# Moving splits and mask rows of an eight-core encoder kernel to earlier stages, and reworking the ends of its two norms

## The chip, the cores and the metric

The kernel runs on the eight NeuronCores of one Trainium2 chip, each core on its own, with no exchange between them. The metric is the device time of the slowest core, in microseconds (us), as a median of several runs. In a profile PE is TensorE, DVE is VectorE, ACT is ScalarE, POOL is GpSimd and SP is SyncE, whose queue issues nearly all DMAs.

## The reference

Two layers over 2048 tokens of width 1024, with 16 learned meta tokens ahead of them. Layer 0 mixes by latent attention, layer 1 by a gated short convolution; each is followed by a layer norm.

```python
proj = h @ w_in                                   # c_q 384, c_kv 256, k_rope 32, z 1024
q = (rms_norm(c_q, q_norm_g) @ w_uq)              # 16 heads, 64 + 32 roped
c_kv = rms_norm(c_kv, kv_norm_g)
k_nope, v = c_kv @ w_uk, c_kv @ w_uv
s = (qn . k_nope + qr . k_rope) * scale           # masked by chunks of 64 frames
o = softmax(s) @ v
h = layer_norm(ALPHA * h + (o * silu(z)) @ w_o)
b, c, u, z = split(h @ conv_w_in, 4)
h = layer_norm(ALPHA * h + (b * conv3(c * u) * silu(z)) @ conv_w_out)
```

The norms take the mean and the variance over the 1024 columns; the answer is in float32.

## The kernel before

Each core owns two blocks of 128 tokens (with two tokens of halo ahead of each, so OC = 260 columns) and computes the latents of all 2064 keys itself. Every large product is made in three passes of float32r: an operand is split into a rounded part (hi) and the rest (lo), and `split_matmul` (lines 58 to 60) adds hi·hi, hi·lo and lo·hi. So each operand costs a copy that rounds, mostly on ScalarE, and a subtraction, mostly on VectorE, for weights also both on GpSimd (`round_hi`, line 76, adds a zero that is repeated). The subtraction of two SBUF tensors and that of a PSUM tensor and an SBUF tensor are both in use.

There are three stages, each a block of its own, so that all engines meet at its end.

**Project** (`stage_project`). 28 tiles of 512 KB come over SP's queue into three buffers: 17 of key inputs (K), 11 of the core's own weights (W, three for the queries and eight for the gate z). Each tile is rounded on ScalarE (`hi`, line 284) and its rest made on VectorE (`lo`, line 423) ahead of its products. The orders of the engines are written out as strings (lines 90 to 92). VectorE's letter C is `inverse_of_cq` (the steps of `inverse_root`, lines 459 to 462), N the three scalings of line 502. GpSimd centres the rope tables, scales the latents, and at its end splits the first q and k weights (lines 263 to 268). SP writes latents and gates back to memory.

**Attend** (`stage_attend`). 16 heads with 8 score chunks each. The order of every engine is a string (lines 564 to 584) that was planned by hand or by a tool: for TensorE q, k and v are the projections of queries, keys and values, S a score chunk, T the transposes of its weights, V the product with the values, w the spreading of the softmax weights, and h, a, x, y, z, o, u, r the path of the four halo rows. T, q, k, v, w and the halo letters share three PSUM banks in turn (`POOLED`, `bank_free`), so each waits for the reader of the bank three items back. ScalarE has E (exponential), H and U (roundings), O; VectorE M (maxima), L and U (rests), O (outputs, with the fold of line 1256), w (`normalise`), b (`units_apart`: three instructions of two columns) and c (`unit_weights`). GpSimd begins with a zeroing of v[:,0] (line 827) and of q_lo's mask rows, turns the first query (line 834), splits the first value weights, rounds the key mask rows twice and the query mask rows four times (lines 851 to 857), and then splits weights as they come. In its tail (`POOL_TAIL`) G is a gate, L a split of latents and X a `uv_low`, the rest of one half of the value weights.

**Mix** (`stage_mix`). 8 tiles of output weights, 32 of convolution weights and 8 of its output weights, 512 KB each, five raw and three split buffers. The first tile is split here by quarters, in turn with the attention output (`FIRST_PARTS`), all roundings on ScalarE and all rests on VectorE. The first two convolution tiles run together, k by k, as the norm of layer 0 gives its blocks; 40 products that are thrown away (`keep_clock`) stand ahead of them. Each norm ends so:

```python
for part in pairs[2:]:                            # GpSimd, line 1470
    tensor_tensor(of[:, part], of[:, part], d_mean, subtract)
for part in pairs[:2]:                            # VectorE, line 1660, then r from the variance
    tensor_tensor(of[:, part], of[:, part], d_mean, subtract)
```

ScalarE makes the root by Ln and Exp (lines 1515 and 1517) while VectorE shifts; VectorE refines it in three steps (lines 1665 to 1667) and scales the eight column blocks (line 1671); ScalarE adds the gain's offset. ScalarE's functions need their table loaded (ACT_TABLE_LOAD in a profile); the loads are placed automatically where a function is first used.

## Time and profile before

| | |
|---|---|
| median of 3 runs | 616.16 us (615.72 to 616.94) |
| the profiled execution | 616.92 us |
| its spans, core by core | 610.4, 615.4, 611.1, 613.4, 611.0, 611.8, 609.5, 613.0 us |
| core shown | core 1, span 615.4 us, mean granted TensorE clock 0.970 |
| TensorE busy | 573.9 us (93%) |
| VectorE, ScalarE, GpSimd busy | 466.9 (76%), 387.9 (63%), 181.9 us (30%) |
| project, attend, mix begin near | 0, 116, 440 us |

Times in the rows are microseconds from the start of the span unless they say ns.
### The profile page before, as it was taken

The page shows a single profiled execution, that of the slowest core. Times are in us where ns is not written, and L with a number is a line of the kernel's source. Part 1 is how long each engine was busy: PE and PEld are TensorE (multiplying, and loading weights), DVE is VectorE, ACT ScalarE, POOL GpSimd, SP SyncE. Part 2 cuts the span into 40 slices and gives each one's busy share as a digit, 9 for nine tenths or more (in the row PEclk, how much of TensorE's full clock was granted, in tenths as well). Part 3 has the DMA queues.
Part 4 walks back from the last instruction along what each step waited for, and adds up shares of the span by engine and source line. Part 5 has one row for each costly group of instructions (what it writes and reads, how often), then busy time and mean ns, then how long its engine had stood idle before and what let it go on. Part 6 is the DMA issues. An engine that isn't in the chain of part 4 may idle for free. (4 is left out here: it accounts for less than half of the span.)

```text
span 615.4 us, 14016 instructions; the slowest of 8 cores (609.5 to 615.4 us)
## 1 busy us (share of the span) xinstructions
PE 573.9 (93%) x4179; PEld 541.7 (88%) x4179; DVE 466.9 (76%) x882; ACT 387.9 (63%) x896; POOL 181.9 (30%) x194
## 2 busy tenths in 40 slices
PE   6899988799999999999999999998799899999992
PEld 5899988699999999999899997797598799999991
DVE  3667577468888899988999866888579576766775
ACT  4376745457877798877887765795544554444334
POOL 5216161373340123202223271367016200000042
PEclk8899998989999999999999999999899799999996
DMA  7767755301100100000010201222385066556502
GB/s 201 180 183 216 208 139 170 85 14 36 53 23 2 31 23 10 28 2 14 15 52 11 87 11 61 101 91 63 140 267 159 1 201 186 185 178 188 162 1 69
DMA packets 23913, 59.16 MB, mean 96 GB/s; under 512 B 3296, under 2 KB 11520, under 8 KB 23296
## 3 DMA queue, kind: packets, MB, share of 16 engines
q1 hardware_dynamic: 23408, 57.67, 31.5%
q8 instruction: 37, 0.61, 0.4%
q10 hardware_dynamic: 432, 0.59, 0.4%
q14 instruction: 36, 0.29, 0.2%
HBM read 53.91 MB, written 4.34 MB: 95 GB/s over the span
## 5 line engine op out<-in xcount | busy, mean ns | idle before, releaser
L929 ACT ACTIVATE room<-b_ring,neg_max 128x384 f32<-128x384 f32 (+2 forms) x128 | 74.1, 582 | 11.4 <-DVE neg_max L1221 10.2
L58 PE MATMUL m_banks<-m_h_hi,m_w_hi 128*128 128x260 f32 x256 | 73.6, 288 | 3.1 <-DVE m_h_lo L1649 3.1
L60 PE MATMUL m_banks<-m_h_hi,m_w_lo 128*128 128x260 f32 x256 | 73.4, 287 | 0.0
L59 PE MATMUL m_banks<-m_h_lo,m_w_hi 128*128 128x260 f32 x256 | 73.4, 287 | 0.0
L1218 DVE TENSOR_REDUCE b_cmax<-b_ring 128x1 f32<-128x384 f32 (+2 forms) x128 | 69.5, 553 | 4.8 <-PE b_ring L60 3.9
L1094 PE MATMUL b_pool<-identity,room 128*128 128x128 f32 (+1 forms) x416 | 64.4, 274 | 2.7 <-DVE o L1308 1.6
L423 DVE TENSOR_TENSOR p_tile_lo<-room,p_tile_hi 128x1024 fp32r<-128x1024 f32 (+2 forms) x30 | 37.7, 1261 | 27.6 <-ACT p_tile_hi L284 26.9
L1243 DVE TENSOR_TENSOR b_pt_lo<-b_pool,b_pt_hi 128x384 fp32r<-128x384 f32 x96 | 52.0, 552 | 7.3 <-ACT b_pt_hi L940 6.3
L1094 PEld LDWEIGHTS b_pool<-identity,room 128*128 128x128 f32 (+1 forms) x416 | 48.8, 137 | 9.5 <-issue 5.4
L940 ACT ACTIVATE b_pt_hi<-b_pool 128x384 fp32r<-128x384 f32 x96 | 45.9, 490 | 15.9 <-PE b_pool L1094 14.9
L834 POOL TENSOR_TENSOR spare<-spare,b_q_sines 32x260 f32<-32x260 f32 x16 | 11.8, 736 | 142.9 <-DVE spare L1231 142.6
L58 PEld LDWEIGHTS m_banks<-m_h_hi,m_w_hi 128*128 128x128 f32 x256 | 49.3, 193 | 3.4 <-issue 3.2
L957 ACT ACTIVATE k_hi<-b_pool 64x416 fp32r<-64x416 f32 (+1 forms) x80 | 40.7, 509 | 16.1 <-PE b_pool L60 14.7
L284 ACT ACTIVATE p_tile_hi<-room 128x1024 fp32r<-128x1024 f32 (+2 forms) x30 | 29.2, 979 | 33.7 <-PE p_banks L60 33.6
L60 PEld LDWEIGHTS m_banks<-m_h_hi,m_w_lo 128*128 128x128 f32 x256 | 49.4, 193 | 0.0
L59 PEld LDWEIGHTS m_banks<-m_h_lo,m_w_hi 128*128 128x128 f32 x256 | 49.3, 193 | 0.0
L1238 DVE TENSOR_TENSOR k_lo<-b_pool,k_hi 64x416 fp32r<-64x416 f32 (+1 forms) x80 | 46.6, 583 | 3.4 <-ACT k_hi L957 1.7
L58 PE MATMUL b_ring<-k_hi,b_q_hi 128*128 128x384 f32 (+2 forms) x128 | 48.5, 379 | 0.7 <-ACT room L929 0.6
L58 PE MATMUL p_banks<-p_wkv_hi,p_tile_hi 128*128 128x288 f32 (+1 forms) x136 | 41.9, 308 | 6.6 <-DVE p_wkv_lo L428 3.4
L1632 DVE TENSOR_TENSOR m_w_lo<-first_mix_raw,m_w_hi 128x1024 fp32r<-128x1024 f32 x29 | 36.0, 1245 | 15.0 <-ACT m_w_hi L1485 14.9
L1485 ACT ACTIVATE m_w_hi<-first_mix_raw 128x1024 fp32r<-128x1024 f32 x29 | 30.4, 1056 | 26.8 <-PE m_banks L60 26.8
L60 PE MATMUL b_ring<-k_hi,b_q_lo 128*128 128x384 f32 (+2 forms) x128 | 43.4, 339 | 0.0
(322 smaller groups left out, 1907.7 us busy)
## 6 DMA issues: line engine op xcount, KB each, us to landing
first_mix_raw<-w_mix SPq DMA_DIRECT2D x30, 512.0 KB, 4.3
m_raw<-w_mix SPq DMA_DIRECT2D x18, 512.0 KB, 4.5
room<-x_keys SPq DMA_DIRECT2D x14, 512.0 KB, 4.5
room<-w_own SPq DMA_DIRECT2D x11, 512.0 KB, 4.6
spare<-w_uq SPq DMA_DIRECT2D x16, 192.0 KB, 2.4
halo_latents_raw<-latents SPq DMA_DIRECT2D x5, 384.0 KB, 3.3
latents<-p_kv SPq DMA_DIRECT2D x3, 512.0 KB, 6.5
spare<-w_kv SPq DMA_DIRECT2D x4, 288.0 KB, 6.8
```

Source lines behind the costliest of these rows:

```text
L58: nc.tensor.matmul(out, w_hi, x_hi, start=start, stop=False)
L59: nc.tensor.matmul(out, w_hi, x_lo, start=False, stop=False)
L60: return nc.tensor.matmul(out, w_lo, x_hi, start=False, stop=stop)
L423: nc.vector.tensor_tensor(t_lo[:, i % SPLIT1, cols], raw[:, i % RAW1, cols], t_hi[:, i % SPLIT1, cols].bitcast(F32), ALU.subtract).then_in ...
L929: nc.scalar.activation(p[:, at:at + w], ring[:, n % RING, 0:w], ACT.Exp, bias=own.nmax[:, u, h:h + 1], accum_out=own.csum[:, u, h, x:x + 1 ...
L940: nc.scalar.activation(to, of, ACT.Copy).then_inc(pt_hi_done, 1)
L957: nc.scalar.activation(to, of, ACT.Copy).then_inc(up_hi, 1)
L1094: last = nc.tensor.transpose(bank[0:keys, c * P:c * P + P], p[:, at + c0:at + c0 + keys], ident[:, :])
L1218: nc.vector.tensor_reduce(cmax[:, unit % 2, x:x + 1], ring[:, n % RING, 0:w], AX, ALU.max).then_inc(m_step, 1)
L1238: nc.vector.tensor_tensor(to, of, hi.bitcast(F32), ALU.subtract).then_inc(up_split, 1)
L1243: nc.vector.tensor_tensor(to, of, hi.bitcast(F32), ALU.subtract).then_inc(pt_split, 1)
L1632: nc.vector.tensor_tensor(w_lo[:, w % SPLIT4], raw[w % RAW4], w_hi[:, w % SPLIT4].bitcast(F32), ALU.subtract).then_inc(w_split, 1)
```

## The change

In the project stage SP asks for the key mask rows and the first value weights behind tile 21, and GpSimd rounds the mask rows twice behind the first q and k splits. At the start of the attend stage GpSimd splits those value weights first and turns the first query; the zeroing of v[:,0] and the query mask rows come behind. The meta block of the values becomes the last part of each group instead of the first. ScalarE runs a one-column Exp ahead of its order. In the tail of the stage ScalarE rounds the first output weight tile (letter t) and GpSimd makes its rest (letter T), into tiles of their own. The written orders of all engines are new throughout; the start of TensorE's goes from `qkkvvkvkkvSSSSqv` to `qkkkvvvvkvkSSSqS`, and only the ends of the orders are shown below. In the mix stage the first parts no longer hold weights, the first two are rounded on VectorE; the fifth raw tile is asked for without a wait. In both norms TensorE makes y less its mean for the last four column blocks in PSUM, by the identity and by a matrix of -1/128, in place of GpSimd; VectorE does the second of its two shifts between the scales of blocks 1 and 2. A one-column Ln stands behind the last convolution product of ScalarE, and the thrown-away products go from 40 to 12. The query's scratch column tile becomes a part of `ang`, with a wait for both sines.

```diff
...
+        with ExitStack() as over:
+            marks_raw = over.enter_context(nc.sbuf_tensor("p_marks_raw", [P, T], F32))[MARKED, :]
...
+                if i == TILES_X + 4:
+                    sp.wait_ge(kv_made, KB)
+                    sp.dma_start(marks_raw, ins["k_marks"]).then_inc(own.late_in, 16)
+                    sp.dma_start(own.first_values_raw, ins["w_uv"][0]).then_inc(own.late_in, 16)
...
+            pool.wait_ge(own.late_in, 32)
+            for e in range(2):
+                round_hi(nc, own.k_hi[MARKED, e], marks_raw, own.zero[MARKED, 0:1]).then_inc(set_, 1)
+            pool.wait_ge(set_, 15)
+            nc.gpsimd.memset(own.warm[:, :], 1.0)
...
+                dve.wait_ge(sined, 2)
...
-    return [0] if j == 0 else [2 * j - 1, 2 * j]
+    return [0] if j == VPARTS - 1 else [2 * j + 1, 2 * j + 2]
...
-    "TkhTSakwxSTSTkxVTSwSVkxxTxVkSSTSVTVTSTSTSyVyVwTVTzTSySTTVVSTSTSyVTVTzVTTSTVTVTSywVTVzTVToVVuuwr"
+    "vSkwhTSakVTxkSxSTSTkxwVTxTVxkSSTSTVVySTTTVVyVTSTSzSTTSVwVSTSTTVVyTSVzTSyTSVTTyVTwVTzTVVoTVuVuwr"
...
-    "HeHyEyvEHOHeEHeyHHEOEHvHwyHEeHOHEHHEHOHyEHEEHoOHbpOwuu"
+    "HHeHEEyvHEHOEEHHvtEOHHEHeywHEOHEyEHEeHHyOEHHEHoOpHbuwOu"
...
-    "mUcmmmLOMMUMLLOLLMLyMywMLOLzLMMyLLOMLMLyMiLLzOLMLLLOLyMbwLzLOLpcOwgf"
+    "MwcLmmLOMmULLMyOLMLLMyMMLLOzMMLLwOLLMLMyLMzOLMyLMLLyOiLwbLzLOpLcOwgf"
...
-    "GGGGLLXLLLLGXGGG"
+    "GGGLLXLLGLLXGTGGG"
...
+            sp.dma_start(q_marks, ins["q_marks"]).then_inc(marks_in, 16)
+            sp.dma_start(own.qr[MARKED, :], ins["halo_marks"]).then_inc(marks_in, 16)
-                if kind in own.w_hi and i == 0:
+                if i == 0:
-                if (kind, i) == ("v", 0):
-                    sp.dma_start(k_marks, ins["k_marks"]).then_inc(marks_in, 16)
-                    sp.dma_start(q_marks, ins["q_marks"]).then_inc(marks_in, 16)
-                    sp.dma_start(own.qr[MARKED, :], ins["halo_marks"]).then_inc(marks_in, 16)
...
-                else:
+                elif letter != "T":
...
-            nc.gpsimd.tensor_tensor(v[:, 0].rearrange("p h d -> p (h d)"), none, none, ALU.add).then_inc(set_, 1)
-            pool.wait_ge(set_, 1)
-            nc.gpsimd.memset(q_lo[MARKED].bitcast(F32), 0.0).then_inc(marked, 1)
-            pool.wait_ge(marked, 1)
+            def split_weights(n, raw):
+                kind = WEIGHTS[n][0]
+                round_hi(nc, w_hi[kind][:, :], raw, zero[:, 0:1]).then_inc(w_hi_done, 1)
+                pool.wait_ge(w_hi_done, n + 1)
+                nc.gpsimd.tensor_tensor(w_lo[kind][:, :], raw, w_hi[kind][:, :].bitcast(F32), ALU.subtract).then_inc(w_split, 1)
+                pool.wait_ge(w_split, n + 1)
-            turned_q = 0
+            split_weights(2, own.first_values_raw)
+            turn(0)
+            nc.gpsimd.tensor_tensor(v[:, 0].rearrange("p h d -> p (h d)"), none, none, ALU.add).then_inc(set_, 1)
+            pool.wait_ge(set_, 1)
+            nc.gpsimd.memset(q_lo[MARKED].bitcast(F32), 0.0).then_inc(marked, 1)
+            pool.wait_ge(marks_in, 32)
+            for e in range(QSLOTS):
+                round_hi(nc, q_hi[MARKED, e], q_marks, zero[MARKED, 0:1]).then_inc(marked, 1)
+            pool.wait_ge(marked, 1 + QSLOTS)
+
+            turned_q = 1
-                if n < len(own.w_hi):
+                if i == 0:
-                pool.wait_ge(w_in[kind], 16 * (i if kind in own.w_hi else i + 1))
-                if i:
-                    pool.wait_ge(up_made, last_up(kind, i - 1) + 1)
-                round_hi(nc, w_hi[kind][:, :], w_raw[kind][:, :], zero[:, 0:1]).then_inc(w_hi_done, 1)
-                pool.wait_ge(w_hi_done, n + 1)
-                nc.gpsimd.tensor_tensor(w_lo[kind][:, :], w_raw[kind][:, :], w_hi[kind][:, :].bitcast(F32), ALU.subtract).then_inc(w_split, 1)
-                pool.wait_ge(w_split, n + 1)
-                if n == 2:
-                    pool.wait_ge(marks_in, 48)
-                    for e in range(2):
-                        round_hi(nc, own.k_hi[MARKED, e], k_marks, zero[MARKED, 0:1]).then_inc(marked, 1)
-                    for e in range(QSLOTS):
-                        round_hi(nc, q_hi[MARKED, e], q_marks, zero[MARKED, 0:1]).then_inc(marked, 1)
-                    pool.wait_ge(marked, 3 + QSLOTS)
+                pool.wait_ge(w_in[kind], 16 * i)
+                pool.wait_ge(up_made, last_up(kind, i - 1) + 1)
+                split_weights(n, w_raw[kind][:, :])
...
+            def first_mix_low(_):
+                pool.wait_ge(l_split, parts_split(len(L_PARTS)))
+                pool.wait_ge(w_hi_done, len(WEIGHTS) + 1)
+                nc.gpsimd.tensor_tensor(own.mix_lo0[:, :], own.mix_raw[:, 0:KD * P], own.mix_hi0[:, :].bitcast(F32), ALU.subtract).then_inc(w_split, 1)
+
-                {"L": split_latents, "G": gate, "X": uv_low}[letter](n)
+                {"L": split_latents, "G": gate, "X": uv_low, "T": first_mix_low}[letter](n)
...
-                        act.wait_ge(set_, 1)
+                        if c == VPARTS - 1:
+                            act.wait_ge(set_, 1)
...
+            def first_mix_hi(_):
+                act.wait_ge(own.mix_in[0], 16)
+                nc.scalar.activation(own.mix_hi0[:, :], own.mix_raw[:, 0:KD * P], ACT.Copy).then_inc(w_hi_done, 1)
+
+            nc.scalar.activation(own.warm[:, :], own.warm[:, :], ACT.Exp)
-                 "y": halo_hi, "o": scale_ol, "p": ol_hi, "b": exp_weights, "u": copy_halo_rows, "v": uv_hi, "w": repeat_weights}[letter](n)
+                 "y": halo_hi, "o": scale_ol, "p": ol_hi, "b": exp_weights, "u": copy_halo_rows, "v": uv_hi, "w": repeat_weights, "t": first_mix_hi}[letter](n)
...
+        SHIFT_BANKS = [[4, 5, 0, 1], [0, 1, 2, 3]]
+        less_mean = lambda layer, m: banks[:, SHIFT_BANKS[layer][m - KD // 2], 0:cols_of(layer)]
-        first_weights = [(w_hi[:, 0, of], w_lo[:, 0, of], raw[0][:, of]) for of in (slice(2 * n * P, 2 * n * P + 2 * P) for n in range(KD // 2))]
+        hi_of = lambda w: w_hi[:, (w - 1) % SPLIT4] if w else own.mix_hi0
+        lo_of = lambda w: w_lo[:, (w - 1) % SPLIT4] if w else own.mix_lo0
-        FIRST_PARTS = [halos] + [part for n in range(KD // 2) for part in (first_weights[n], quarters[n])]
-        FIRST_NEEDS = {2 * n: 2 * n + 3 for n in range(KD // 2)}
+        FIRST_PARTS = [halos] + quarters
+        FIRST_NEEDS = {2 * n: n + 2 for n in range(KD // 2)}
...
-                if w == RAW4:
-                    sp.wait_ge(first_split, len(FIRST_PARTS))
-                elif w > RAW4:
+                if w > RAW4:
...
-                pool.wait_ge(d_copied, 2 * layer + 2)
-                pool.wait_ge(centred, len(SHIFTS) * (layer + 1))
-                pool.wait_ge(squared, len(SHIFTS) * (layer + 1))
-                pool.wait_ge(meant, layer + 1)
-                for part in pairs[2:]:
-                    nc.gpsimd.tensor_tensor(of[:, part], of[:, part], spread_out(d_mean[:, 0:n], 2), ALU.subtract).then_inc(shifted, 1)
...
-            act.wait_ge(w_in[0], 16)
-            for to, _, of in FIRST_PARTS:
+            for to, _, of in FIRST_PARTS[2:]:
...
+                            act.wait_ge(set_, 3)
+                            nc.scalar.activation(warm[:, :], means[:, 0:1], ACT.Ln)
...
+                    for m in range(KD // 2, KD):
+                        nc.tensor.matmul(less_mean(layer, m), own.ident[:, :], y_of(layer)[:, m], start=True, stop=False)
+                    pe.wait_ge(set_, 3)
+                    pe.wait_ge(d_copied, 2 * layer + 2)
+                    for m in range(KD // 2, KD):
+                        nc.tensor.matmul(less_mean(layer, m), minus[:, :], d_mean[:, 0:n], start=False, stop=True).then_inc(shifted, 1)
...
-                    keep_clock(nc, bank(w)[:, 0:OC], g_hi[:, 0, 0:P], g_hi[:, 0, :], 40)
+                    keep_clock(nc, bank(w)[:, 0:OC], g_hi[:, 0, 0:P], g_hi[:, 0, :], 12)
...
-                for part in pairs[:2]:
-                    steps[0] += 1
-                    nc.vector.tensor_tensor(of[:, part], of[:, part], spread_out(d_mean[:, 0:n], 2), ALU.subtract).then_inc(dve_step, 1)
+
+                def shift(part):
+                    then(nc.vector.tensor_tensor(of[:, part], of[:, part], spread_out(d_mean[:, 0:n], 2), ALU.subtract))
+
+                shift(pairs[0])
+                    if m == 2:
+                        shift(pairs[1])
-                        dve.wait_ge(shifted, 2 * layer + (m - KD // 2) // 2 + 1)
-                    nc.vector.scalar_tensor_tensor(of[:, m], of[:, m], ln[:, layer, 0, m:m + 1], r, ALU.mult, ALU.mult).then_inc(scaled, 1)
+                        dve.wait_ge(shifted, KD // 2 * layer + m - KD // 2 + 1)
+                    nc.vector.scalar_tensor_tensor(of[:, m], less_mean(layer, m) if m >= KD // 2 else of[:, m], ln[:, layer, 0, m:m + 1], r, ALU.mult, ALU.mult).then_inc(scaled, 1)
...
+            for hi, _, of in FIRST_PARTS[:2]:
+                then(nc.vector.tensor_copy(hi, of))
-                dve.wait_ge(first_hi_done, n + 1)
+                if n >= 2:
+                    dve.wait_ge(first_hi_done, n - 1)
...
+            own.mix_hi0 = sb(last, "first_mix_hi", [P, KD * P], F32R)
...
+                own.mix_lo0 = sb(over, "first_mix_lo", [P, KD * P], F32R)
+            with ExitStack() as over:
...
-                own.zero = sb(queries, "zero", [P, 1])
+                own.zero, own.warm = sb(queries, "zero", [P, 1]), sb(queries, "warm", [P, 1])
-                own.first_in = queries.enter_context(nc.semaphore("first_weights_in"))
+                own.first_in, own.late_in = (queries.enter_context(nc.semaphore(n)) for n in ("first_weights_in", "marks_and_values_in"))
+                own.first_values_raw = own.spare[:, T:T + WEIGHT_WIDTH["v"]]
```

## Rows read from the trace of the kernel before

**Rows 1.** Windows of the profile by stage: length, each engine's busy time (instructions), granted clock, DMA

```profile
220.00:260.00 40.00, 39.94 (x286) 38.19 (x285) 36.87 (x81) 33.69 (x92) 11.60 (x14) 1.00 0.08 23
...
481.00:489.00 8.00, 8.00 (x47) 7.97 (x47) 3.94 (x7) 5.06 (x13) 3.11 (x4) 0.65 0.00 0
```

**Rows 2.** Line 1256's median, then timeline: start, length, engine, line, tiles, [idle before <- releaser]

```profile
L1256 DVE TENSOR_TENSOR o<-spare x16: 283/290/1307, 173.7 to 434.8; 64x128 f32<-64x128 f32 x16
...
173.40 0.74 POOL L834 TENSOR_TENSOR spare<-spare,b_q_sines 32x260 f32<-32x260 f32 x1 [9.33 <-DVE spare L1231]
...
173.69 0.60 DVE L1256 TENSOR_TENSOR o<-spare 64x128 f32<-64x128 f32 x1
...
424.13 2.38 POOL L910 TENSOR_TENSOR uv_lo<-first_mix_raw,uv_hi 128x1024 fp32r<-128x1024 f32 x1
...
424.42 2.11 DVE L1287 TENSOR_TENSOR b_e<-neg_max 128x2 f32<-128x2 f32 x1
```

**Rows 3.** Timeline of GpSimd: last split of the projection, and the mask rows' roundings

```profile
93.69 0.73 POOL L267 TENSOR_TENSOR wk_lo<-spare,wk_hi 128x256 fp32r<-128x256 f32 x1
...
122.71 7.21 POOL L76 TENSOR_TENSOR k_hi<-room,zero 32x2064 fp32r<-32x2064 f32 x2 [0.20 <-POOL b_wv_lo L849]
```

**Rows 4.** DMA issues: target<-source, queue, count, KB each, us to landing

```profile
room<-k_marks SPq DMA_DIRECT2D x1, 258.0 KB, 4.1
```

**Rows 5.** Timeline of VectorE in the projection

```profile
94.30 0.43 DVE L461 SCALAR_TENSOR_TENSOR spare<-spare 128x260 f32<-128x260 f32 x1 [0.47 <-DVE spare L460]
...
95.44 1.23 DVE L423 TENSOR_TENSOR p_tile_lo<-room,p_tile_hi 128x1024 fp32r<-128x1024 f32 x1 [0.17 <-DVE spare L462]
...
97.37 1.28 DVE L502 SCALAR_TENSOR_TENSOR spare<-spare,p_gq 128x260 f32<-128x260 f32 x3
```

**Rows 6.** Timeline of TensorE, projection and border into attention

```profile
96.92 0.36 PE L58 MATMUL p_banks<-p_xo_hi,p_tile_hi 128*128 128x260 f32 x1 [1.82 <-DVE p_tile_lo L423]
...
101.75 0.37 PE L58 MATMUL p_banks<-p_xo_hi,p_tile_hi 128*128 128x260 f32 x1
...
122.76 0.28 PE L58 MATMUL b_pool<-b_wv_hi,lat_hi 128*16 128x256 f32 x1 [2.81 <-POOL b_wv_lo L849]
...
124.06 0.36 PE L58 MATMUL b_pool<-b_wv_hi,lat_hi 128*128 128x256 f32 x1 [0.45 <-DVE k_lo L1238]
```

**Rows 7.** Waits: engine, line <- whom, us in total, times, longest

```profile
ACT p_tile_hi L284 <- PE p_banks L60: 33.6, 22, 5.2
```

**Rows 8.** Timeline of ScalarE and VectorE, start of attention

```profile
119.75 1.28 ACT L957 ACT_TABLE_LOAD   x1 [4.39 <-POOL spare L834]
...
121.57 1.22 DVE L1238 TENSOR_TENSOR b_q_lo<-spare,b_q_hi 96x260 fp32r<-96x260 f32 x1 [2.92 <-ACT b_q_hi L957]
```

**Rows 9.** Timeline of ScalarE, TensorE and VectorE, start of the mix stage

```profile
440.29 1.28 ACT L1525 ACT_TABLE_LOAD   x1 [2.59 <-PEq L642]
...
447.55 0.36 PE L58 MATMUL m_banks<-m_g_hi,m_w_hi 128*128 128x260 f32 x1 [0.19 <-DVE m_w_lo L1632]
...
449.80 0.43 DVE L1682 SCALAR_TENSOR_TENSOR m_y<-m_x,m_banks 128x260 f32<-128x260 f32 x1 [1.26 <-DMA m_taps<-taps]
```

**Rows 10.** Timeline of TensorE, GpSimd, ScalarE and VectorE, norm of layer 0

```profile
470.92 1.04 PE L1568 MATMUL m_banks<-m_sq,m_means 128*128 128x260 f32 x4
...
473.49 3.50 POOL L1471 TENSOR_TENSOR m_y<-m_y,m_d_mean 128x520 f32<-128x520 f32 x2 [3.23 <-ACT m_d_mean L1512]
...
474.09 0.42 ACT L1517 ACTIVATE m_rt<-m_rt 128x260 f32<-128x260 f32 x1
...
475.74 1.53 DVE L1665 TENSOR_TENSOR m_tmp<-m_rt 128x260 f32<-128x260 f32 x1
...
480.64 0.56 PE L58 MATMUL m_banks<-m_h_hi,m_w_hi 128*128 128x260 f32 x1 [3.06 <-DVE m_h_lo L1649]
```

**Rows 11.** Timeline of ScalarE and VectorE, norm of layer 1

```profile
604.00 1.28 ACT L1515 ACT_TABLE_LOAD   x1 [0.40 <-DVE m_var L1657]
...
606.32 1.27 DVE L1665 TENSOR_TENSOR m_tmp<-m_rt 128x256 f32<-128x256 f32 x1
```

More of the change, by code:

```diff
@@ L116, in stage_project @@
         cq = free[:, 0:KQ * OC].rearrange("p (k t) -> p k t", t=OC)
-        qms, qrt, qtmp = (free[:, (KQ + n) * OC:(KQ + n + 1) * OC] for n in range(3))
+        qms, qrt = (free[:, (KQ + n) * OC:(KQ + n + 1) * OC] for n in range(2))
+        qtmp = ang[:, 0:OC]
         EARLY_Z = KD - 2
@@ L580 @@
-    "mUcmmmLOMMUMLLOLLMLyMywMLOLzLMMyLLOMLMLyMiLLzOLMLLLOLyMbwLzLOLpcOwgf"
+    "RUUUUUUUUUUMMMRUMMMUULRLMMLULUMMMUMURMLLLMLLMUUURLMOLULMUOLMUMURMLMMLLMOMLMLMUUMUMULLOMLMUUULMUUULMLMUOLMULMULRMLMLMLOUU"
+    "LRMMLLLMMMLLOMUULMLOLMUUMULLMOLLMMULROLLMLMUOLMLMUURLMLMLMMLMUULUOLMMUMUULLMULMUOUMUMLMUMULMMURLMLMMMOLLUUMLROLLMULLMLMO"
+    "LUMULMURMLLMMLULOMUMUMLLORMMLLMLMMUORLLMMLLMLUMLOUUMURLOLMLMLLMUOUUbULMMULMUcLLMUMLOMMUwLMLUwOMUwLMMULUwUMMLaULUMbmLMmLU"
+    "MwcLmmLOMmULLMyOLMLLMyMMLLOzMMLLwOLLMLMyLMzOLMyLMLLyOiLwbLzLOpLcOwgf"
@@ L605 @@
 WEIGHT_WIDTH = {"q": KQ * P, "k": KKV * P, "v": KKV * GH * VH}
-assert WEIGHTS[:2] == [("q", 0), ("k", 0)]
+assert WEIGHTS[:3] == [("q", 0), ("k", 0), ("v", 0)]
 WEIGHT_FIRST = {w: next(u for u in UPS if u[:2] == w) for w in WEIGHTS}
@@ L692, in stage_attend @@
         uk_raw = own.spare[:, 0:PAIRS * KVL].rearrange("p (i c) -> p i c", c=KVL)
-        k_marks, q_marks = (own.room[MARKED, n * T:n * T + w] for n, w in ((0, T), (1, OC)))
+        q_marks = own.room[MARKED, 0:OC]
         cell = lambda b: (b - 1) // 2 if b else NB // 2
@@ L761, in up_views @@
             blocks = v_blocks(c)
-            rows = META if c == 0 else P
+            rows = META if c == VPARTS - 1 else P
             made = bank[0:rows, 0:len(blocks) * GH * VH].rearrange("p (b h d) -> p b h d", h=GH, d=VH)
@@ L1051, in score @@
                 if n == 0:
-                    pe.wait_ge(marked, 3 + QSLOTS)
+                    pe.wait_ge(marked, 1 + QSLOTS)
                 at = h % QSLOTS
@@ L1444, in _ @@
             nc.gpsimd.memset(half_means[:, :], 2.0 / D).then_inc(set_, 1)
+            nc.gpsimd.memset(minus[:, :], -1.0 / P).then_inc(set_, 1)
             adds = [0]
@@ L1614, in _ @@
                     for at in tiles:
-                        last = split_matmul(nc, bank(at)[:, 0:n], w_hi[:, at % SPLIT4, cols], w_lo[:, at % SPLIT4, cols], hi[:, k], lo[:, k], k == 0, k == KD - 1)
+                        last = split_matmul(nc, bank(at)[:, 0:n], hi_of(at)[:, cols], lo_of(at)[:, cols], hi[:, k], lo[:, k], k == 0, k == KD - 1)
                         if k == KD - 1:
```

24 lines of the change are left out of this document (11 added, 13 removed).

## The prediction

> **What bounds the kernel now.** I read the windows by stage first. The long middle is held by TensorE: from 220 to 260 us it is busy for 39.94 of 40 us [rows 1]. A wait taken away ahead of this stretch therefore moves all that follows, and a wait put ahead of it does so too. The reader should look for the places where TensorE stands still: inside the projection, at the border into attention, near the end of attention, at the border into the last stage, and at the two norms. The timelines of those places give the terms below. The granted clock is read in the same rows: between 481 and 489 us this core, the slowest of eight, had 0.65 of it, a mix of the 1.2 and 2.4 GHz levels [rows 1].
>
> I then looked at who ends each wait. One pattern decides this case. A VectorE instruction that reads two tensors from SBUF waits while a GpSimd instruction is running, to its end. The fold at line 1256 takes 0.29 us by its median and 0.60 us where it starts 0.29 us into a GpSimd sum of 32 partitions (173.69 against 173.40) [rows 2]. The minimum of two columns at line 1287, a few tenths of a microsecond of work, took 2.11 us: it began 0.29 us after a 2.38 us GpSimd split, and both ended at about 426.5 [rows 2]. So it is no sharing: the loser stands still. Where VectorE reads one operand from PSUM, I see no such stretching.
>
> **Part 1, the key mask rows in the projection.** Their two roundings take 7.21 us of GpSimd, 3.6 us each [rows 3]. In the kernel before they run beside VectorE work that reads PSUM, so they hold nobody. The change puts them behind the first q and k splits, whose last one ends at 93.69 + 0.73 = 94.42 [rows 3]. The inputs are there by then: the marks and the value weights are asked for beside projection tile 21, some 20 us earlier, and the marks took 4.1 us to land [rows 4]. What is then due on VectorE is the two steps of lines 461 and 462, the split of the next tile, three scalings and the split of the tile behind it, all with two SBUF tensors ([rows 5] has three of them). Step by step: line 461 runs 94.30 to 94.73; the first rounding takes the place and holds it to 98.33; line 462, of the same size, runs to 98.76; the second rounding, already waiting, holds it to 102.37; the tile split (1.23, ready at 95.44 before) ends at 103.60. TensorE waited for exactly that split: it started at 96.92 [rows 6]. It would start at 103.85: **6.9 us later**, and nothing between there and the border gives it back. That is the largest term. The bounds: if VectorE wins each race, its split runs on time, the three scalings and the next split (1.28 us from 97.37, and 1.23 as before) wait for both roundings instead, and that split ends about 106.4 where TensorE began on it at 101.75 [rows 6], so 4.7 us at least; if the clock also falls after the long idle, up to 1.7 us more on a core that did not lose it here before. Below that only "no lock" is left, a rival.
>
> The Trainium skill (page "SBUF — State Buffer", section "SBUF: two separate sides") says that GpSimd and VectorE share a port pair as an exclusive lock for a whole instruction and "the loser fully blocks". [...] By it the sum is the one given; without it the 6.9 us would be nought.
>
> The two new transfers (258 and 256 KB) stand ahead of tile 22 in SP's queue. ScalarE's tile splits waited 33.6 us in all for TensorE, in 22 waits [rows 7], not for transfers, so I cost them at nothing; uncovered they cost at most the 4.1 us of the marks. The Trainium skill (same page, section "Door 1: The DMA port swizzle") says that 32 partitions reach only part of the SBUF ports, which would lengthen that transfer and still leave it under the cover.
>
> **Part 2, the border into attention.** Before, TensorE did q and two k parts, then waited 2.81 us for the value weights and 0.45 us for a bank; the first full value block began at 124.06 [rows 6]. After, the weights' split (GpSimd 2.5 us) fills the time in which VectorE rotates q, so the turn of q ends as before. ScalarE then starts at 119.75 with the rounding instead of the 1.28 us table load [rows 8]: 1.28 us earlier. VectorE's q_lo would start at 120.25 but GpSimd's zeroing of v[:,0] now runs there, to about 121.3, so it ends near 121.9 (before 121.57 + 1.22 = 122.79) [rows 8]; the first k part is free at 123.1 and the value block starts at 123.2. TensorE has by then one k part (1.15 us) more and the meta block (0.7 us) less behind it: (124.06 - 123.2) + 1.15 - 0.7 = **1.3 us earlier**. Bounds 0.5 (another lock hit) and 3.0 (the half-clock stretch at 124.8 to 128.2 goes too, 1.7 us). The q mask rows and the halo marks keep their cover: the first score stands behind eleven projections.
>
> **Part 3, the first output weights split inside attention.** Added: a ScalarE copy of 1024 columns and a GpSimd subtraction of 1024 columns, the kind that took 2.38 us [rows 2], directly behind the second half of the value-weight split of the same kind. GpSimd's tail has time for it. But VectorE's three small two-tensor steps of letter b fall there. Before, they met one such split (2.11 us). Now the letter is behind w, so the weighting and TensorE's bank are free, but it can meet both: the rest of one (1.1) and the whole of the other (2.4), 3.5 us against 2.1: **1.4 us later**, and what follows b (a split that a value product needs) is late by it. Bounds -2 (b slips past both) and +4 (both in full and a half-clock stretch). The rewritten orders elsewhere I take as nothing, since TensorE is full there.
>
> At the border, before, ScalarE loaded a table from 440.29 [rows 9] and then split weights and inputs by turns; output tile 1 began at 447.55 [rows 9]. After, VectorE does the halo and the first quarter alone beside the table load: two copies and two subtractions, about 1.8 us from 440.3, TensorE starts at 442.3; the other quarters come every 0.6 us; tile 1's split ends at 445.4 and it starts at 445.6: **1.95 us earlier**. What is late next is output tile 3: its split stands behind a VectorE step that waited for a transfer to 449.80 [rows 9] and ends about 451.4, when TensorE arrives; I take 0.15 off: **1.8 us**. Bounds 1.2 and 2.0.
>
> **Part 4, the norm of layer 0.** Before, GpSimd's two shifts held the pair from 473.49 to 476.99, and r*r ran to 475.74 + 1.53 = 477.27 instead of 0.43 us; the root had been ready at 474.51 [rows 10]. After, with GpSimd out: one shift (0.6, half the 1.23 of a 1024 split) ends at 474.0, r*r 474.6 to 475.05, 2.2 us sooner. The second shift now stands between scales 1 and 2 and gives 0.7 back: **1.5 us**. The eight single-precision products that replace GpSimd's (some 0.5 us each: two of that kind took 1.04 [rows 10]) end near 476.8, ahead of need, and fill TensorE together with 12 warming products instead of 40. Its idle ahead of 480.64 was 3.06 us [rows 10] and would be about 1. This core had 0.65 of its clock in the 8 us behind it [rows 1], which costs 0.35 x 8 = 2.8 us, and a little ahead of it, some 3 in all; I take half of that back, **1.7 us**, bounds 0 and 3.
>
> **Part 5, the norm of layer 1.** The load of 1.28 us at 604.00 goes [rows 11], so the root is ready at 604.94 instead of 606.22; r*r takes 0.43 instead of 1.27 [rows 11]. The chain is 2.15 us sooner at its end; the second shift gives 0.7 back; the eight scales take what they took: **1.45 us**. Bounds 0.2 (a second load returns ahead of the exponential) and 2.
>
> **Sum.** Against this execution (616.92 us, its slowest span 615.4): + 6.9 - 1.3 + 1.4 - 1.8 - 1.5 - 1.7 - 1.45 = + 0.55, so 617.5. It stood 0.76 above the median of 616.16; I take that off: **616.7 us**. A difference of 0.2%, 1.2 us, is about what a measurement of this kernel can tell from no change, and this is inside it.
>
> **Rivals.** *The mask rows hold nobody* (a one-tensor GpSimd rounding of 32 partitions leaves VectorE alone): 616.7 - 6.9 = 609.8. For it: no row shows this very form against a two-tensor VectorE step. Against: the 32-partition sum did block [rows 2]. Chance 0.17. *The lesser hit*: VectorE wins the first race or the tail lets b through: 616.7 - 2.2 - 1.4 = 613.1. For it: gaps of 0.1 us decide. Against: a waiting GpSimd got its turn after each VectorE step in the norm [rows 10]. Chance 0.15. *Slower*: the end of attention, where b meets both splits in full and TensorE, standing still, falls to 1.2 GHz for a stretch: 616.7 + 2.6 + 1.0 = 620.3. It decides from the point where b is reached within 1 us of the first split's start. For it: TensorE stood still there before and the clock fell. Against: w now leads b. Chance 0.19. *It does not do what it says*: the early Ln table lacks Exp, or early Exp is loaded again; then 1.3 is missing, 618.0. Against: one load served both at 604.00 [rows 11]. Chance 0.04.
>
> **How the numbers follow.** My forecast has 0.45, with a range of its own of 615 to 619: 0.25 inside 0.2%, 0.14 slower, 0.06 faster. Faster: 0.17 + 0.15 + 0.06 = 0.38. Same: 0.25 + 0.02 = 0.27. Slower: 0.14 + 0.19 + 0.02 = 0.35. The range reaches from the first rival's 609.8, cut to 610.3, to 620.8; it leaves out the lower half of the first rival and the worst tails.
>
> **What would show it.** Right: in the projection a tile_lo, or the inverse root ahead of it, of over 3 us; TensorE idle of some 8 us near 95; no table load ahead of the first q_hi; output tile 1 some 2 us after less border; r*r at 0.43 in both norms; no load in the last norm. Wrong: TensorE idle near 96 still about 1.8 us with the roundings beside it, or letter b at 0.3 us.

## The result, and the profile after

The changed kernel has a median of 618.6 us (19 runs; the kernel before beside it 616.16). The ratio is 1.004, with a 95% interval of 1.0022 to 1.0058: slower by 0.4%, or 2.4 us. The ratios leave out executions in which one half of the cores ran over 1% longer at a lower clock. A second set of runs gave 1.0032 (0.9991 to 1.0074), which alone could not be told from no change. The forecast of 616.7 us said "hardly any change"; the time lies inside the range and inside the main case's own 615 to 619, but on the slower side.

In the profiled execution (625.32 us) cores 0 and 1 ran for 158 us at a granted clock of 0.81 (27 to 185 us); 15 of its 19 executions had no core with a mean clock under 0.95. I therefore read core 2. The views are the list of cores, then the timelines of the places of [rows 3 to 11].

```profile
core 0: 623.1 us, clock 0.936
core 1: 621.9 us, clock 0.940
core 2: 612.4 us, clock 0.982
...
core 6: 614.5 us, clock 0.984
core 7: 612.2 us, clock 0.981
```

The timelines of GpSimd, VectorE and TensorE in the projection (start, length, engine, line, operation, idle time before it):

```profile
93.77 7.39 POOL L76 TENSOR_TENSOR k_hi<-p_marks_raw,zero 32x2064 fp32r<-32x2064 f32 x2 [0.20 <-POOL wk_lo L274]
...
93.96 3.72 DVE L474 SCALAR_TENSOR_TENSOR spare<-p_ang,spare 128x260 f32<-128x260 f32 x1
97.86 4.39 DVE L435 TENSOR_TENSOR p_tile_lo<-room,p_tile_hi 128x1024 fp32r<-128x1024 f32 x1 [0.17 <-DVE spare L474]
...
102.50 0.56 PE L58 MATMUL p_banks<-p_xo_hi,p_tile_hi 128*128 128x260 f32 x1 [8.22 <-DVE p_tile_lo L435]
```

The inverse root's last step began 0.19 us after the first rounding and took 3.72 us; the tile's split took 4.39 instead of 1.23. They are those of [rows 5], and TensorE's idle of 8.22 us stands against the 1.82 of [rows 6]. Its first product then takes 0.56 us instead of 0.36: the granted clock was 0.50, the 1.2 GHz level, from 98.4 to 108.7 us.

The border into attention, the same way:

```profile
122.99 1.28 ACT L1056 ACT_TABLE_LOAD   x1 [0.80 <-PEq L97]
...
126.59 1.47 POOL L852 TENSOR_TENSOR b_v<-zero 128x768 fp32r<-128x768 f32 x1
...
127.06 1.28 DVE L1261 TENSOR_TENSOR b_q_lo<-spare,b_q_hi 96x260 fp32r<-96x260 f32 x1 [1.57 <-ACT b_q_hi L975]
...
129.61 0.36 PE L58 MATMUL b_pool<-b_wv_hi,lat_hi 128*128 128x256 f32 x1 [1.70 <-DVE k_lo L1261]
```

The table load now lies ahead of the first rounding, beside TensorE's first projection, and one wait of 1.70 us stands in the place of 2.81 + 0.45 [rows 6]. The new order also puts more work ahead of the first score. Here are TensorE's windows from the first query projection to that score, core 1 of the kernel before and then core 2 of the kernel after (length, busy, instructions, granted clock, DMA):

```profile
116.34:133.29 16.95, 13.69 (x81) 0.90 0.22 52
```

```profile
123.18:138.97 15.79, 14.09 (x99) 1.00 0.13 36
```

The 18 products more are two full value groups (1.41 us each) less the meta block (0.7 us): 2.1 us of work that stood behind the first score before.

Then something that no row of before had shown. Near 364 us GpSimd splits the transposed key weights, and VectorE's fold (line 1256 of before, median 0.29 us [rows 2]) falls into it:

```profile
362.94 4.57 POOL L892 TENSOR_TENSOR b_v<-spare,b_v 128x2048 fp32r<-128x2048 f32 x1
...
364.24 3.42 DVE L1279 TENSOR_TENSOR o<-spare 64x128 f32<-64x128 f32 x1
...
369.00 0.36 PE L58 MATMUL b_pool<-b_wv_hi,lat_hi 128*128 128x256 f32 x1 [2.81 <-DVE b_v L1261]
```

The fold waited from 364.24 to the end of the subtraction at 367.5; TensorE stood still for 2.81 us in what I had called a full stretch. The tail of attention, first a wait of TensorE in the kernel before, then the kernel after:

```profile
427.62 0.63 PE L1094 MATMUL b_pool<-identity,room 128*128 128x128 f32 x4 [1.59 <-DVE o L1308]
```

```profile
428.29 2.43 POOL L922 TENSOR_TENSOR uv_lo<-first_mix_raw,uv_hi 128x1024 fp32r<-128x1024 f32 x1
...
432.08 2.38 POOL L927 TENSOR_TENSOR first_mix_lo<-first_mix_raw,first_mix_hi 128x1024 fp32r<-128x1024 f32 x1
...
429.23 0.54 DVE L1331 TENSOR_TENSOR o<-o,b_pool 128x384 f32<-128x384 f32 x1
429.69 1.05 DVE L1310 TENSOR_TENSOR b_e<-neg_max 128x2 f32<-128x2 f32 x1
```

Before, TensorE waited 1.59 us (1.59 to 1.70 over the eight cores) for VectorE's weighting (letter w, line 1308), which stood behind letter b. Now w (line 1331) comes first, letter b met only the rest of one split (1.05 us, 2.11 in [rows 2]), TensorE has no wait over 0.3 us there, and the split of the output weights lay beside VectorE steps that read PSUM. The start of the mix stage in the kernel before, then the mix stage and the norms after:

```profile
440.28 1.96 PE L66 MATMUL m_banks<-o,identity 128*128 128x256 f32 x8 [1.81 <-PEq L642]
```

```profile
443.40 3.53 PE L66 MATMUL m_banks<-o,identity 128*128 128x256 f32 x8 [2.03 <-PEq L655]
...
446.58 0.47 PE L58 MATMUL m_banks<-m_g_hi,first_mix_hi 128*128 128x260 f32 x1
...
451.87 0.42 DVE L1713 SCALAR_TENSOR_TENSOR m_y<-m_x,m_banks 128x260 f32<-128x260 f32 x1 [2.12 <-DMA m_taps<-taps]
...
476.63 0.43 DVE L1694 TENSOR_TENSOR m_tmp<-m_rt 128x260 f32<-128x260 f32 x1 [0.52 <-ACT m_rt L1537]
...
481.46 0.36 PE L58 MATMUL m_banks<-m_h_hi,m_w_hi 128*128 128x260 f32 x1 [1.66 <-DVE m_h_lo L1676]
...
602.40 0.42 ACT L1535 ACTIVATE m_rt<-m_var 128x256 f32<-128x256 f32 x1 [0.41 <-DVE m_var L1684]
...
603.43 0.42 DVE L1694 TENSOR_TENSOR m_tmp<-m_rt 128x256 f32<-128x256 f32 x1 [0.53 <-ACT m_rt L1537]
```

The first eight products of the stage take 3.53 us instead of 1.96, as the granted clock was 0.50 from 443.2 to 446.6 us, and the first output product follows them without a wait.

r*r takes 0.43 and 0.42 us (before 1.53 and 1.27, [rows 10, 11]), no table load stands ahead of the root in the last norm (before 1.28 us, [rows 11]), TensorE's idle ahead of the first convolution is 1.66 instead of 3.06 [rows 10], and the first product behind it takes 0.36 us and the next 0.28: the clock holds.

Where the time went, as medians over cores of the distance between two landmarks on TensorE, read from each core's timeline (before: 8 cores; after: cores 2 to 7, without the stretch at 0.81; A is the seventh own tile of the projection, B the first query projection, C the first score, D the first output product, E the first mean square of norm 0, F the first convolution product, G that of norm 1):

| stretch | before | after | difference |
|---|---|---|---|
| start to A | 96.2 | 102.4 | +6.2 |
| A to B | 17.9 | 19.95 | +2.0 |
| B to C | 16.8 | 15.8 | -1.1 |
| C to D | 309.1 | 308.9 | -0.3 |
| D to E | 22.5 (22.5 to 22.5) | 22.4 (21.5 to 25.8) | -0.1 |
| E to F | 14.5 | 13.3 | -1.2 |
| F to G | 115.4 | 113.9 | -1.5 |
| G to the end | 18.4 | 16.9 | -1.5 |

They sum to +2.5, near the 2.4 us of the medians, though these are medians over cores and the metric is the slowest core. B to C and C to D do not hold the same work before and after: with the 2.1 us of value projections counted where they stood before, the differences would be -3.1 for B to C and +1.8 for C to D.

### The profile page after: what moved, and what is told of

Same layout as the page of the kernel before. It is cut to its first block and busy times, and to the rows that moved or that the text cites. A ratio compares the mean times of both kernels' runs of the same rounds, so it can differ in the third digit from the quotient of the medians.

```text
span 623.1 us, 14010 instructions; the slowest of 8 cores (612.2 to 623.1 us)
## 1 busy us (share of the span) xinstructions
PE 586.3 (94%) x4183; PEld 555.3 (89%) x4183; DVE 466.3 (75%) x880; ACT 387.6 (62%) x893; POOL 178.7 (29%) x193
## 5 line engine op out<-in xcount | busy, mean ns | idle before, releaser
L58 PE MATMUL m_banks<-m_h_hi,m_w_hi 128*128 128x260 f32 x256 | 72.3, 282 | 1.7 <-DVE m_h_lo L1676 1.7
L59 PE MATMUL m_banks<-m_h_lo,m_w_hi 128*128 128x260 f32 x256 | 72.1, 282 | 0.0
L435 DVE TENSOR_TENSOR p_tile_lo<-room,p_tile_hi 128x1024 fp32r<-128x1024 f32 (+2 forms) x30 | 40.2, 1347 | 33.3 <-ACT p_tile_hi L296 32.5
L58 PE MATMUL p_banks<-p_wkv_hi,p_tile_hi 128*128 128x288 f32 (+1 forms) x136 | 43.6, 320 | 5.1 <-DVE p_wkv_lo L440 3.5
L60 PEld LDWEIGHTS m_banks<-m_h_hi,m_w_lo 128*128 128x128 f32 x256 | 48.1, 188 | 0.0
L59 PEld LDWEIGHTS m_banks<-m_h_lo,m_w_hi 128*128 128x128 f32 x256 | 48.0, 188 | 0.0
L1659 DVE TENSOR_TENSOR m_w_lo<-first_mix_raw,m_w_hi 128x1024 fp32r<-128x1024 f32 x29 | 35.5, 1228 | 15.8 <-ACT m_w_hi L1505 15.7
L59 PE MATMUL b_ring<-k_lo,b_q_hi 128*128 128x384 f32 (+2 forms) x128 | 44.1, 344 | 0.0
```

Of the source, the lines that this page charges most:

```text
L58: nc.tensor.matmul(out, w_hi, x_hi, start=start, stop=False)
L59: nc.tensor.matmul(out, w_hi, x_lo, start=False, stop=False)
L60: return nc.tensor.matmul(out, w_lo, x_hi, start=False, stop=stop)
L435: nc.vector.tensor_tensor(t_lo[:, i % SPLIT1, cols], raw[:, i % RAW1, cols], t_hi[:, i % SPLIT1, cols].bitcast(F32), ALU.subtract).then_in ...
L1659: nc.vector.tensor_tensor(lo_of(w), raw[w % RAW4], hi_of(w).bitcast(F32), ALU.subtract).then_inc(w_split, 1)
```

## The experiments

Twelve runs were made, each beside runs of the kernel before, in four sessions (the record numbers the chips 5, 10, 8 and 8). Eight of them (seven kernels) showed a stretch at 0.81 in the mix stage, which costs the core that has it 11.5 us from F to G alone. It hides the effect in the ratio, so for these I read cores without it, and say which.

**Mask rows back** (session 1):

```diff
-            pool.wait_ge(own.late_in, 32)
-            for e in range(2):
-                round_hi(nc, own.k_hi[MARKED, e], marks_raw, own.zero[MARKED, 0:1]).then_inc(set_, 1)
+            pool.wait_ge(own.late_in, 16)
...
+            for e in range(2):
+                round_hi(nc, own.k_hi[MARKED, e], k_marks, zero[MARKED, 0:1]).then_inc(marked, 1)
             for e in range(QSLOTS):
```

> The changed kernel with only its key mask rows (transfer and both roundings) put back into the attend stage; the early value weights keep their transfer and place. Lock theory: TensorE's idle ahead of the seventh own tile is 1.8 us again instead of 8.2, the granted clock stays 1.0 behind it, so the way from there to attention is 17.9 us instead of 20.7: 9.2 us less per core; the roundings beside attention's PSUM work give back 0 to 1. Median 609 to 610.5, ratio to before about 0.99. Rival, the early transfers ahead of the tiles in SP's queue made the idle: half of them are still there, idle over 4 us, median 614 or more.

Measured: 623.45 us, ratio 1.0129 (1.010 to 1.0157), as six cores ran at 0.81 from 446 us on. Cores 2 and 3 did not: 607.6 and 608.9 us, against 612.2 to 617.0 of cores 2 to 7 of the changed kernel. A comes at 95.85 again with an idle of 1.8, so the value weights' early transfer is not the cause. A to B is 19.4, not 17.9, since the clock fell once for 3 us even so, as it did on three of eight cores before; C to D is 310.5 on these two cores, 1.6 us longer than in the changed kernel, so a part is given back inside attention. Of it, 0.68 us is a second wait of TensorE for GpSimd's split of the query weights (at 133.3 us on core 2). Both cores also had the clock fall near 365 us that four of the six cores of the changed kernel had. The rest I have not traced.

**Mask rows alone** (session 1): the two transfers' first one and both roundings in the project stage, everything else as before.

> The kernel before with only the key mask rows moved into the project stage. Lock theory: idle 8.2 us and half clock behind it, 9 us per core slower than before: median about 625, ratio 1.015. Rival, the idle needs the transfer of the value weights or another part of the change: ratio under 1.005.

The list of TensorE's waits on core 4, 80 to 135 us (total, times, longest):

```profile
PE p_banks L58 <- DVE p_tile_lo L432: 9.1, 2, 8.3
```

The idle is 8.3 us without any other part of the change. Cores 4 to 7 had spans of 616.5 to 619.1 us, median 617.6, against 611.6 of all cores of the kernel before in that session: +6.0, less than the 9 expected. B to C took 15.2 us on three of them against 16.8: the half-clock stretch there was missing. The median over its runs, 637.15, has other disturbances in it and gives no ratio; its one undisturbed run took 621.65 us, 6.3 above the 615.32 beside it.

**In pieces** (session 1): each rounding as eight instructions of 258 columns.

```diff
+                for n in range(8):
+                    of = slice(n * T // 8, (n + 1) * T // 8)
+                    round_hi(nc, own.k_hi[MARKED, e, of], marks_raw[:, of], own.zero[MARKED, 0:1]).then_inc(set_, 1)
```

> The changed kernel with each mask rounding in eight instructions of 258 columns instead of one of 2064, the same work. Lock for one instruction: VectorE waits at most one piece (about 0.46 us) at each step; idle ahead of the seventh own tile 2.5 to 3.5 us, no half clock, median 610.5 to 612.5. Rival, the two engines share a bandwidth and VectorE loses by the amount of work: idle still about 8 us, median 618 or more.

Core 4, timelines of GpSimd and VectorE:

```profile
93.32 11.23 POOL L76 TENSOR_TENSOR k_hi<-p_marks_raw,zero 32x258 fp32r<-32x258 f32 x13 [0.20 <-POOL wk_lo L274]
...
93.52 0.70 DVE L476 SCALAR_TENSOR_TENSOR spare<-p_ang,spare 128x260 f32<-128x260 f32 x1
94.39 1.39 DVE L437 TENSOR_TENSOR p_tile_lo<-room,p_tile_hi 128x1024 fp32r<-128x1024 f32 x1 [0.17 <-DVE spare L476]
```

The same work beside the same VectorE steps costs them 0.27 us (0.70 for 0.43) and 0.16 us (1.39 for 1.23). It is GpSimd now that waits: 13 pieces in 11.23 us, 0.86 each with their waits. TensorE's longest idle is 2.2 us. Cores 0, 1, 4 and 5 had spans of 604.6 to 611.4 us; the other four ran at 0.81 behind 446 to 450 us, and the ratio is 1.0141. So one instruction's length is what counts, not the amount of work, and the rival of a shared bandwidth is out: the same work cost VectorE 0.43 us over these two steps instead of 6.45.

**Idle filled** (session 1): 66 products thrown away ahead of A.

> The changed kernel with 66 products that are thrown away ahead of the seventh own tile, in the time in which TensorE waits; nothing else differs. Clock theory: the tile begins as late as before (GpSimd still holds VectorE), but the granted clock stays 1.0 and the way from there to attention is 17.9 us instead of 20.7: median 615.5 to 616.5. Rival, the 2.8 us behind the idle come from late transfers or a slower VectorE: no change, 618.6.

The windows over 20 us from A's neighbourhood, TensorE alone (busy, instructions, granted clock, DMA), first of the changed kernel's core 2, then of this kernel's core 4:

```profile
102.00:122.00 20.00, 19.15 (x136) 0.83 0.29 100
```

```profile
102.00:122.00 20.00, 18.26 (x151) 1.00 0.33 108
```

A comes about as late as in the changed kernel (101.8 in the median, 102.4 there), but A to B is 17.9 to 18.0 on all eight cores against 19.95. So 2.0 us of the changed kernel's loss is the clock that falls behind the idle. The time was 627.6 us all the same, with six cores at 0.81 from 449 to 452 us on.

**The changed kernel again, the norms alone, the tiles earlier** (session 2). The norms alone are the kernel before with the ends of both norms changed, the early Ln and 12 products for 40. The third kernel asks for the second and third output tiles ahead of the last gates.

> The changed kernel itself once more, as a control, since three variants of it showed most cores at a granted clock of 0.81 from near 446 us to the end. Theory that the stretch belongs to what the variants have in common with the changed kernel (all eight cores full at the start of the mix stage), on a chip that is near its limit: some cores show it here too, ratio 1.01 to 1.02. Rival, it needs the variants' earlier or more even arrival at the mix stage: no core at 0.81 behind 440 us, ratio 1.002 to 1.006.

> The kernel before with only the ends of both norms changed (last four column blocks less their mean by TensorE in PSUM, second shift between the scales, early Ln, 12 products thrown away instead of 40). As predicted: norm of layer 0 1.2 to 1.5 us shorter from its first mean square to the first convolution product, the convolutions 1.5 us shorter by the clock, norm of layer 1 1.45 shorter: 4.2 to 4.6 us less in all, median 611 to 612, ratio 0.993. Rival, the norms' gain comes only with the other start of the mix stage: ratio 0.998 or more.

> The changed kernel with the second and third output weight tiles asked for ahead of the last two gates in SP's queue instead of behind them, about 7 us earlier. Theory that the late request crowds the transfers at the start of the mix stage and costs up to 3 us on the core that comes last (23 to 26 us from output tile to norm on some cores, 21.5 on others): all cores at 21.5 to 22, median 1 to 2 us below the changed kernel. Rival, the crowding comes from eight cores that start together: no change.

The changed kernel: 1.0032, no core at 0.81 in the profile. The norms alone: **612.1 us, ratio 0.9898 (0.9831 to 0.9965)**, faster than both kernels. Two runs of the kernel before beside it (623.2 and 623.5 us, with two cores at a mean clock of 0.94) make this ratio too good: the median of its four undisturbed runs is 611.1 us, against 615.4 of the kernel before, which is 4.2 us or 0.7% less. E to F 13.1, F to G 114.4, G to the end 16.9, together 4.0 us less than before, and D to E 22.5 on six of eight cores. The tiles earlier: D to E still from 21.5 to 26.0 us, so the late request is not what spreads it. Its runs were too disturbed for a ratio.

What the spread is, the changed kernel's slowest core in session 2 shows (core 6, timelines of ScalarE, VectorE, TensorE):

```profile
455.68 1.06 ACT L1505 ACTIVATE m_w_hi<-m_raw 128x1024 fp32r<-128x1024 f32 x1 [5.59 <-DMA m_raw<-w_mix]
...
458.07 0.43 DVE L1713 SCALAR_TENSOR_TENSOR m_y<-m_x,m_banks 128x260 f32<-128x260 f32 x1 [6.47 <-DMA m_taps<-taps]
...
459.78 0.41 PE L58 MATMUL m_banks<-m_g_hi,m_w_hi 128*128 128x260 f32 x1 [2.33 <-DVE m_w_lo L1659]
```

ScalarE waited 5.59 us for the fourth tile and VectorE 6.47 for the taps (before 0.89 and 1.26 on core 1), and the clock fell behind TensorE's wait.

**Key weights in pieces, sixth tile later, and two with the mask rows back** (session 3). The first:

```diff
-                round_hi(nc, uk_hi, uk_raw, zero[:, 0:1]).then_inc(uk_hi_done, 1)
+                for n in range(4):
+                    of = slice(2 * n, 2 * n + 2)
+                    round_hi(nc, uk_hi[:, of], uk_raw[:, of], zero[:, 0:1]).then_inc(uk_hi_done, 1)
```

and likewise the subtraction. The second (its tile has the index 5, and the section on the change calls it the fifth raw tile):

```diff
-                if w > RAW4:
+                if w == RAW4:
+                    sp.wait_ge(first_split, len(FIRST_PARTS))
+                elif w > RAW4:
```

> The changed kernel with the rounding and the subtraction of the transposed key weights on GpSimd in four pieces of 512 columns each, instead of two instructions of 2048 (3.60 and 4.57 us). Lock theory: the new order puts VectorE's fold (3.42 us instead of 0.29) into the subtraction, TensorE then waits 2.8 us near 370 us and falls to half clock for 3 us; in pieces the fold waits at most 1.2 us, both are gone, and the way from the first score to the mix stage is 3 to 4 us shorter (308.5 to about 305). Rival, the wait near 370 us belongs to the order of VectorE's own work: under 0.5 us less.

> The changed kernel with the sixth mix tile (index 5) asked for only when the first parts are split, as in the kernel before. Transfer theory: asked for without a wait, it and its followers share the memory with the core's inputs and tiles 3 and 4, for which ScalarE waited up to 5.6 us; with the wait back all cores need 21.5 to 22 us from the first output product to the norm (changed kernel: 21.5 to 26.7), the slowest core gains 1 to 3 us. Rival, the crowding is that of eight cores arriving within 2 us: the spread stays.

> The changed kernel with the key mask rows back in the attend stage and the key weights in four pieces. Sum by the lock theory: 6.4 and 3.5 us less per core than the changed kernel, spans of 602 to 606 and a median near 606, if no core runs at a granted clock of 0.81 behind the border. If the stretch at 0.81 comes again (as in the first run with the mask rows back), 4 to 6 cores lose 11.5 us in the mix stage: 618 to 620.

> The changed kernel with the mask rows back in the attend stage, and with the first output weight tile split in the mix stage as in the kernel before (no letters t and T, first parts by turns). Theory that the stretch at 0.81 is set off by the full start of the mix stage: no core at 0.81, median 609 to 611; from the first output product to the norm 22.5 us on every core, letter b not delayed. Rival, it comes from what lies ahead of the mix stage: 4 to 6 cores at 0.81 as before, 622 or more.

Key weights in pieces, core 4, the fold's line (its shortest, median and longest of 16, in ns):

```profile
L1283 DVE TENSOR_TENSOR o<-spare x16: 282/289/591, 169.9 to 436.3; 64x128 f32<-64x128 f32 x16
```

No fold is longer than 0.59 us, TensorE has no wait between 340 and 380 us, and C to D is 304.8 us on the two cores without 0.81 (304.5 over all eight, where 0.81 begins behind D) against 308.9: the hit had cost **4.1 us**, 2.8 as a wait and most of the rest as a clock fallen for 3 us on four of six cores. Spans of the cores without 0.81 were 609.5 and 610.1 (the other six 621.3 to 623.5); the median is no measure of the edit.

Sixth tile later: ratio 1.026 (1.0244 to 1.0276), with 0.81 on six cores from 453 us. Of the two others one took 21.5 us from D to E and one 22.9: the transfer theory is left open, as two cores can't tell.

The mask rows back with the key weights in pieces: 619.12 us, 1.0063 (1.0049 to 1.0077), with all eight cores at 0.81 from 440 to 444 us on. D comes at 434.3 to 437.3 us, against 438.2 to 443.6 before: ahead by 4.5 us in the median, and then it loses 11.5 from F to G. With the old start of the mix stage: 622.83 us, 1.0134, all eight cores at 0.81 from 445 to 448 us. So the new start of the mix stage isn't needed to set it off.

**The same once more** (session 4):

> The same kernel as the run with the mask rows back and the key weights in pieces, once more in a session of its own. The runs fall by session: of the seven variants of the changed kernel in the first and third sessions all had cores at a granted clock of 0.81 behind the border, the changed kernel itself and its variant in the second had none. If the stretch belongs to the session (the chip and its state): none here, spans of 602 to 606, median 605 to 607. If it belongs to the kernel: all cores at 0.81 from near 441 us, median near 619 again, and the changed kernel is spared because it stands still longer ahead of it.

Again 620.21 us, 1.0084 (1.0052 to 1.0116), all eight cores at a mean clock of 0.936 to 0.942. The windows of 105 us inside the convolutions, for this kernel's core 4 and core 0 of the norms alone:

```profile
480.00:585.00 105.00, 105.00 (x790) 0.81 0.53 159
```

```profile
480.00:585.00 105.00, 105.00 (x873) 1.00 0.52 161
```

TensorE is never idle in either, and issues 790 products instead of 873. For this kernel the stretch comes in both sessions tried. The chip alone does not make it: in sessions 1, 3 and 4 all 48 runs of these variants of the changed kernel had two or more cores with a mean clock under 0.95, and only 5 of the 33 runs of the kernel before beside them. The changed kernel had the stretch in none of its two profiles at this place, yet the kernel with the sixth tile later, which is the same up to the mix stage, had it. What decides is open: the changed kernel was not run in sessions 1, 3 and 4, so no run parts what the variants change from the chips they ran on.

## Why the prediction was right and wrong, step by step

**Mask rows in the projection, +6.9.** The largest term, its sign and its mechanism held: VectorE's steps stood still for the whole GpSimd instruction, and TensorE's idle grew by 6.4 us (8.22 - 1.82). The rule cited from the Trainium skill ("SBUF — State Buffer", section "SBUF: two separate sides"), that the engine that comes second is blocked for the other's whole instruction, agrees with 3.72 and 4.39 us here, at 32 partitions and with a repeated zero as second operand. The 0.5 between 6.9 and 6.4 is my chain: I had line 462 (0.43 us) run by itself between the two roundings, but they took 7.39 us together, hardly more than the 7.21 of [rows 3]. The two transfers cost nothing, as forecast: GpSimd began on the mask rows 0.20 us behind its last split. The rival *the mask rows hold nobody* is out. Of the lesser hit the first half is out, as VectorE did not win the first race; its second half, the tail that lets b through, came true.

**The clock behind that idle, named as a bound and priced at nothing.** This step failed in its size: it cost 2.0 us in the median, shown by filling the idle. I had written that the core shown had lost it here before; the other cores had not all done so, and with 8 us of idle every core did, for 7 to 10 us instead of 3.

**Border into attention, -1.3.** B to C shows -1.1, but with 2.1 us more work in it, so the border gained about 3.1, the upper bound named. Counted as the prediction counts it, the first full value block came 6.43 us behind the first query projection (129.61 - 123.18) instead of 7.72 (124.06 - 116.34): 1.29 + 1.15 - 0.7 = 1.7 us earlier, where 1.3 was forecast. The rest is the half-clock stretch, which seven of eight cores had before and none has now; without it B to C took 15.2 us instead of 16.8 in the mask rows alone, so it was worth 1.6 us. The prediction had left that to the bound.

**"The rewritten orders elsewhere I take as nothing, since TensorE is full there".** This step failed. It cost 4.1 us: the new order puts VectorE's fold into GpSimd's 4.57 us subtraction, the same mechanism as the largest term. The subtraction stood in the trace before too, without a victim. I had applied the lock to what the diff moved, and not to each long GpSimd instruction against the new order beside it.

**Tail of attention, +1.4.** Wrong in its sign. C to D is 0.3 shorter with the fold's 4.1 put in and 2.1 of work taken out, so the rest gained about 2.3. Letter b met 1.05 us of the first split and none of the second. TensorE's wait of 1.6 to 1.7 us there, and the fallen clock behind it (426 to 429 us on most cores), are gone; instead the clock now falls once at the border, on every core. The wait had been for w, which stood behind b, so that w now leads b, which I weighed against the slower rival, was the effect itself. The traces show this; no run changed that order alone. The slower rival is out as a mechanism: the kernel got slower by the orders and the clock.

**Start of the mix stage, -1.8.** From the stage's first product to E the best cores took 24.7 us instead of 25.8, a gain of 1.1. I had the first output product 2.0 us behind the stage's first; it came 2.6 to 3.2 us behind, against 3.3 before, as the eight products ahead of it ran at the half clock. What the earlier operands gave, the clock mostly took. From D to E other cores lost up to 4.2 us against 22.5, the slowest with the waits for transfers shown above; I had named the taps' wait as next, but not that it would grow to 6.47 us. The slowest core sets the time, so this step is worth about nothing in the median and costs in the maximum.

**Norms, -1.5, -1.7 (clock) and -1.45.** Measured -1.2, -1.5 and -1.5, and 4.0 together when made alone, against 4.65.

So the total came near by luck: misses of +2 (clock behind the idle), +4 (fold) and +1.7 us (start of the mix stage) met -1.8 (border) and -3.7 us (tail). The forecast was inside its range for a reason that was only half its own.

## What to carry to other kernels

Before moving GpSimd work, list every GpSimd instruction over 1 us and lay each against the VectorE steps with two SBUF operands that stand beside it in the new order, not only against those beside what was moved; cut such instructions into pieces of half a microsecond where they must run there. Price an idle of TensorE with the clock behind it. And test parts one by one: here the norms alone were 0.7% faster, while the whole was slower.

## What the runs showed that I had not expected

A wait does not always cost its length: with pieces VectorE lost 0.2 us per step and GpSimd gave way. And there is a granted clock of 0.81 that stays. It lasted 158 us from 27 to 185 us, 160 us in the mask rows alone (111 to 271), and 159 to 165 us where it began between 440 and 453. Behind its end at 185 us TensorE stayed as full, at the full clock (core 0: busy for 108.94 of the 110 us from 190 us on). It takes cores in pairs: in all 48 runs of these variants the cores with a mean clock under 0.95 are 0 and 1, 2 and 3, 4 and 5, or 6 and 7 together. It costs F to G 11.5 us (113.9 to 125.4). It took back more than each of these seven kernels had gained ahead of it.
